# Branch projections of a decoder step as seven block products a pair of tiles, with partial sums copied from a running bank

### What is the reference?

```python
def merge(oa, ob, gm, W):                     # oa, ob: 512 wide, of the two attentions
    pa = oa.reshape(N, L, A_WIDTH) @ W['w_br_a']      # 512 -> 1024
    pb = ob.reshape(N, L, B_WIDTH) @ W['w_br_b']
    g = jax.nn.sigmoid(gm)
    return (g[:, :, 0] * pa + g[:, :, 1] * pb) @ W['w_o']

x = x + merge(oa, ob, gm, W)
x = x + mem_attend(x, mkv, W)                 # needs past memory keys (km) and values (vm)
x = x + conv_ffn(x, buf, W)
```

### What does the change do?

Each pair of output tiles of a branch is treated as a 2 x 2 block product (two tiles of output features, two halves of the columns, two halves of the 512 input features), done in seven products of two matmuls each. Four of them (x1 to x4) add up in one bank, and ScalarE copies the bank out after each; two more (z1, z2) share a bank in the same way; y has its own. The sums of weights are made on GpSimd, the sums of columns and the output quarters on VectorE. Of the eight branch chunks three stay in the ring and five get buffers of their own, loaded by SyncE in advance. Sums and buffers lie where km and vm lie later, so km and vm are now issued by SyncE once the merged rows are complete, behind the load of the fourth W_o chunk.

```diff
+    br_more = at(17016, KD - HELD, KD * P)
+    br_s = at(0, 2, 4, 2, 2 * P)
+    br_t1, br_t2, br_t4 = at(4096, 2, 2, HALF), at(5184, 2, 2, HALF), at(6272, 2, 2, HALF)
...
     def on_sync(sp):
-        for c in range(N_BR + CLOSE_RING, N_ALL):
+        sp.wait_ge(m.v_used, 8)
+        for n in range(HELD, KD):
+            sp.dma_start(br_more[:, n - HELD, :], d["w_close"][N_BR + n:N_BR + n + 1].rearrange("a p k n -> p (a k n)"))\
+                .then_inc(br_in, 16)
+        for n in range(HELD):
+            sp.wait_ge(br_full, br_done("x4" if n == 1 else "y", n // 2, 1))
+            sp.wait_ge(br_sum, SUM0 + 4 * (n // 2 + 1))
+            load_chunk(sp, N_O + n)
+        for c in range(N_O + CLOSE_RING, N_ALL):
             used, value = chunk_used(c - CLOSE_RING)
             sp.wait_ge(used, value)
             load_chunk(sp, c)
             if c == N_O + CLOSE_RING:
                 sp.wait_ge(merged_ready, KD)
+                sp.dma_start(km, d["past_km"].rearrange("n p h t -> p n h t")).then_inc(km_in, 16)
+                sp.dma_start(vm, d["past_vm"].rearrange("n p k f -> p n k f")).then_inc(vm_in, 16)
                 sp.wait_ge(m.stored, 16 * 7)
                 sp.dma_start(mk, d["o_mk"]).then_inc(mk_in, 16)
                 sp.dma_start(mv, d["o_mv"]).then_inc(mk_in, 16)
...
     def on_pool(pool):
+            pool.tensor_tensor(s[:, S1], w21, w22, ALU.add).then_inc(br_sum, 1)
+            pool.tensor_tensor(s[:, S2], s[:, S1], w11, ALU.subtract).then_inc(br_sum, 1)
+            pool.tensor_tensor(s[:, S3], w11, w21, ALU.subtract).then_inc(br_sum, 1)
+            pool.tensor_tensor(s[:, S4], w12, s[:, S2], ALU.subtract).then_inc(br_sum, 1)
...
     def on_act(act):
-        act.dma_start(km, d["past_km"].rearrange("n p h t -> p n h t")).then_inc(km_in, 16)
-        act.dma_start(vm, d["past_vm"].rearrange("n p k f -> p n k f")).then_inc(vm_in, 16)
+        def keep(kind, n, b, to, bank):
+            act.wait_ge(br_full, br_done(kind, n, b))
+            act.copy(to, ps[:, bank, 0:HALF]).then_inc(br_kept, 1)
...
     def on_pe(pe):
-        for n in range(KD):
-            for b in range(2):
-                tile(2 * n + b, [(N_BR + n, 4 * b, 4)], lambda k: m.oa[:, 4 * b + k, :])
+        def br_product(out, w, rhs, begins):
+            for k in range(2):
+                last = pe.matmul(ps[:, out, 0:HALF], w[:, k * P:(k + 1) * P], rhs[:, k, :],
+                                 start=(begins and k == 0), stop=(k == 1), skip_group_check=not begins)
+            last.then_inc(br_full, 1)
...
+        def x2(n):
+            pe.wait_ge(br_sum, SUM0 + 4 * n + 2)
+            pe.wait_ge(br_t, T0 + 2)
+            for b in range(2):
+                pe.wait_ge(br_kept, kept("x1", n, b))
+                br_product(x_bank(n, b), br_s[:, n % 2, S2, b], br_t2[:, b], False)
...
+        x1(0)
+        for n in range(BR_PAIRS):
+            y(n)
+            if n + 1 < BR_PAIRS:
+                x1(n + 1)
+            if n == 0:
+                pe.wait_ge(m.so_out, 20)
+            x2(n)
+            z1(n)
+            x3(n)
+            z2(n)
+            x4(n)
...
     def on_dve(dve):
+        def merge(n, p):
+            t = 2 * n + p
+            rows = br_rows[p]
+            for b in range(2):
+                dve.scalar_tensor_tensor(out=rows[b], in0=sig[:, b * KD + t, :], scalar=1.0, in1=rows[b],
+                                         op0=ALU.add, op1=ALU.mult).then_inc(br_made, 1)
+            dve.wait_ge(br_made, made(f"gated{p}", n, 1))
+            dve.tensor_tensor(merged[:, t, :], rows[0], rows[1], ALU.add).then_inc(merged_ready, 1)
+            dve.wait_ge(merged_ready, t + 1)
+            merged_sums(t)
+
+        for n in range(BR_PAIRS):
...
+            dve.wait_ge(br_made, made("12", n, 1))
+            merge(n, 0)
+            dve.wait_ge(br_kept, kept("x4", n, 1))
+            merge(n, 1)
```

More of the change, by code:

```diff
@@ L335, in project @@
     m.NJOB, m.NVAL = NJOB, NVAL
+    m.spent = ((val_in, 16), (col_full, 1), (mem_summed, KD - 1), (col_ready, 1), (squared, 2 * KD), (summed, KD - 1))
     def root_space(r):
@@ L1978, in finish @@
     low, total, row_group, g_q = at(47904, 2, QT), at(47912, 2, QT), at(47920, 2), at(47922, 1)
-    branch_b = at(36984, NT)
+    BR_PAIRS, HELD = KD // 2, 3
+    br_more = at(17016, KD - HELD, KD * P)
+    br_s = at(0, 2, 4, 2, 2 * P)
+    br_t1, br_t2, br_t4 = at(4096, 2, 2, HALF), at(5184, 2, 2, HALF), at(6272, 2, 2, HALF)
+    one_1, one_2, one_3, one_4 = at(12664, 2, 2, HALF), at(13752, 2, HALF), at(14296, 2, HALF), at(14840, 2, HALF)
+    br_rows = [[at(36984, NT), at(44600, NT)], [at(45144, NT), at(45688, NT)]]
+    branches = m.oa.rearrange("p (b h k) t -> p b h k t", b=2, h=2)
+    br_order = [("x1", 0)]
+    for n in range(BR_PAIRS):
+        br_order += [("y", n)] + ([("x1", n + 1)] if n + 1 < BR_PAIRS else [])
+        br_order += [("x2", n), ("z1", n), ("x3", n), ("z2", n), ("x4", n)]
+    kept_order = [kind for kind in br_order if kind[0] not in ("y", "z2")]
+    made_order = [(what, n) for n in range(BR_PAIRS) for what in ("11", "22", "12", "gated0", "gated1")]
     o_t1, o_t2, o_t4, o_s = at(37528, 4, HALF), at(38616, 4, HALF), at(28280, 4, HALF), \
@@ L2001, in finish @@
     u, c, gate = at(0, 2, 2, CW), at(4 * CW, 2, CW), at(6 * CW, CW)
-    T_O, T_Q, T_M, T_UP, T_DOWN = 16, 24, 28, 36, 80
+    T_O, T_Q, T_M, T_UP, T_DOWN = 0, 8, 12, 20, 64
     N_BR, N_O, N_Q, N_M, N_UP, N_ALL = 16, 24, 32, 36, 40, 84
+    (br_in, IN0), (br_full, FULL0), (br_sum, SUM0), (br_t, T0), (br_kept, KEPT0), (br_made, MADE0) = m.spent
     x_in, past_in = sem("fx_in"), sem("past_in")
@@ L2049, in full, with br_done, kept, made @@
         return t + 1 - KD
+    def br_done(kind, n, b):
+        return FULL0 + 2 * br_order.index((kind, n)) + b + 1
+    def kept(kind, n, b):
+        return KEPT0 + 2 * kept_order.index((kind, n)) + b + 1
+    def made(what, n, b):
+        return MADE0 + 2 * made_order.index((what, n)) + b + 1
+    def br_chunk(n):
+        return ring[:, slot(N_BR + n), :] if n < HELD else br_more[:, n - HELD, :]
+    def br_landed(engine, n):
+        if n < HELD:
+            engine.wait_ge(chunk_in[slot(N_BR + n)], landed(N_BR + n))
+        else:
+            engine.wait_ge(br_in, IN0 + 16 * (KD - HELD))
+    def br_block(n, h):
+        return br_chunk(n).rearrange("p (b h n) -> p b h n", b=2, h=2)[:, :, h, :]
+    def in_ring(c):
+        return c if c < N_BR + HELD else c - (KD - HELD)
+    def slot(c):
+        return in_ring(c) % CLOSE_RING
+    def landed(c):
+        return 16 * (in_ring(c) // CLOSE_RING + 1)
+    Z_BANK, Y_BANK = 2, 4
+    def x_bank(n, b):
+        return (0, 6)[n % 2] + b
     def o_bank(i, j):
@@ L2062, in chunk_used @@
     def chunk_used(c):
-        if c < N_O:
-            return acc_full, 2 * (c - N_BR) + 2
         if c < N_Q:
@@ L2077, in load_chunk @@
     def load_chunk(queue, c):
-        queue.dma_start(ring[:, c % CLOSE_RING, :], d["w_close"][c:c + 1].rearrange("a p k n -> p (a k n)"))\
-            .then_inc(chunk_in[c % CLOSE_RING], 16)
+        queue.dma_start(ring[:, slot(c), :], d["w_close"][c:c + 1].rearrange("a p k n -> p (a k n)"))\
+            .then_inc(chunk_in[slot(c)], 16)
     m.load_chunk = load_chunk
     def on_sync(sp):
-        for c in range(N_BR + CLOSE_RING, N_ALL):
+        sp.wait_ge(m.v_used, 8)
[7 more added lines that the diff above has]
+        for c in range(N_O + CLOSE_RING, N_ALL):
             used, value = chunk_used(c - CLOSE_RING)
@@ L2123, in sum_squares @@
                 pool.tensor_tensor(acc[:, :], acc[:, :], of[:, k, :], ALU.add).then_inc(summed, 1)
+        pool.wait_ge(m.o_dil_full, 2)
+        for n in range(BR_PAIRS):
+            w11, w12 = br_block(2 * n, 0), br_block(2 * n, 1)
+            w21, w22 = br_block(2 * n + 1, 0), br_block(2 * n + 1, 1)
+            s = br_s[:, n % 2]
+            br_landed(pool, 2 * n)
+            br_landed(pool, 2 * n + 1)
+            if n >= 2:
+                pool.wait_ge(br_full, br_done("z2", n - 2, 1))
+            pool.tensor_tensor(s[:, S1], w21, w22, ALU.add).then_inc(br_sum, 1)
+            pool.wait_ge(br_sum, SUM0 + 4 * n + 1)
+            pool.tensor_tensor(s[:, S2], s[:, S1], w11, ALU.subtract).then_inc(br_sum, 1)
+            pool.tensor_tensor(s[:, S3], w11, w21, ALU.subtract).then_inc(br_sum, 1)
+            pool.wait_ge(br_sum, SUM0 + 4 * n + 2)
+            pool.tensor_tensor(s[:, S4], w12, s[:, S2], ALU.subtract).then_inc(br_sum, 1)
         pool.wait_ge(merged_ready, KD)
@@ L2176, in on_act, with keep_first @@
         act.dma_start(row_group[:, :], d["row_group"]).then_inc(rows_in, 16)
-        act.dma_start(vm, d["past_vm"].rearrange("n p k f -> p n k f")).then_inc(vm_in, 16)
+        def keep(kind, n, b, to, bank):
+            act.wait_ge(br_full, br_done(kind, n, b))
+            act.copy(to, ps[:, bank, 0:HALF]).then_inc(br_kept, 1)
+        def keep_first(n):
+            for b in range(2):
+                if n >= 2:
```

(141 more changed lines are left out.)

### Where does the old version spend its time?

One profiled execution on the slowest core, in us unless ns is written; L12 is line 12 of the kernel. 1 busy time (PEld: TensorE's weight loads), 2 busy tenths in 40 slices (PEclk: granted clock), 3 DMA queues, 4 the chain that ended last, 5 costly groups with the idle time before them and its releaser, 6 DMA issues.

```text
span 1270.2 us, 19608 instructions
## 1 busy us (share of the span) xinstructions
PE 1242.2 (98%) x6934; PEld 979.2 (77%) x6934; DVE 668.9 (53%) x1517; ACT 363.6 (29%) x743; POOL 204.0 (16%) x396
## 2 busy tenths in 40 slices
PE   7999999999999999999999999999999999999999
PEld 6788765887877766766788887687888888888887
DVE  3776612585555525124135643339878788873331
ACT  4766741444444422112100015321121212110000
POOL 1000000433334425124000110131000101000000
PEclk9999999899999999999999999999999999999999
DMA  6342314423322689899292311022222222312240
GB/s 227 122 163 67 141 47 178 154 71 98 101 68 86 225 289 353 311 325 333 68 402 96 133 61 40 26 74 70 80 84 83 84 83 83 121 54 92 92 157 18
DMA packets 80868, 170.17 MB, mean 134 GB/s; under 512 B 10529, under 2 KB 48354, under 8 KB 79874
## 3 DMA queue, kind: packets, MB, share of 16 engines
q1 hardware_dynamic: 62962, 110.94, 26.1%
q10 hardware_dynamic: 13648, 47.49, 10.0%
q0 software_dynamic: 4160, 10.49, 2.5%
HBM read 159.07 MB, written 9.81 MB: 133 GB/s over the span
## 4 chain that ended last, share of the span: by engine, by line
PE 91%; DVE 4%; ACT 2%; issue 2%; DMA 1%; POOL 0%; ACTq 0%; DVEq 0%; SPq 0%; POOLq 0%
PE ps L2544 19%; PE ps L2581 11%; PE ps L2323 10%; PE ps L1617 9%; PE ps L491 9%; PE ps L1085 6%; PE ps L2356 4%; PE ps L546 3%; PE ps L1018 2%; PE ps L990 2%; PE ps L1004 2%; PE ps L473 1%; PE ps L2404 1%; PE ps L494 1%; PE ps L531 1%
## 5 line engine op out<-in xcount | busy, mean ns | idle before, releaser
L2544 PE MATMUL ps<-arena 128*128 128x272 f32 x1120 | 257.1, 392 | 0.8 <-DVE arena L2883 0.8
L2544 PEld LDWEIGHTS ps<-arena 128*128 128x128 f32 x1120 | 212.7, 190 | 45.1 <-DVE arena L2883 1.2
L491 PE MATMUL ps<-arena 128*128 128x272 f32 x512 | 122.9, 399 | 6.7 <-DVE arena L606 6.7
L1617 PE MATMUL ps<-arena 128*128 128x272 f32 x512 | 121.8, 395 | 0.5 <-PE ps L1717 0.5
L2581 PE MATMUL ps<-arena 128*128 128x272 f32 x528 | 121.8, 392 | 0.0
L491 PEld LDWEIGHTS ps<-arena 128*128 128x128 f32 x512 | 98.9, 194 | 27.4 <-issue 6.7
L1617 PEld LDWEIGHTS ps<-arena 128*128 128x128 f32 x512 | 95.8, 190 | 26.9 <-issue 8.4
L2581 PEld LDWEIGHTS ps<-arena 128*128 128x128 f32 x528 | 100.3, 190 | 20.7
L1085 PEld LDWEIGHTS ps<-arena 128*128 128x128 f32 x768 | 90.3, 196 | 11.9 <-issue 11.4
L1085 PE MATMUL ps<-arena 128*128 128x128 f32 (+1 forms) x768 | 95.9, 283 | 1.8 <-DVE arena L1212 1.8
L2271 ACT ACTIVATE arena<-arena 128x560 f32<-128x560 f32 x44 | 35.3, 848 | 159.2 <-DVE arena L2898 152.5
(11 more groups left out here) (374 smaller groups left out, 1736.7 us busy)
## 6 DMA issues: line engine op xcount, KB each, us to landing
arena<-in_w_close SPq DMA_DIRECT2D x68, 512.0 KB, 3.5
arena<-in_pages_cmp SPq DMA_DIRECT2D x128, 128.0 KB, 2.2
arena<-in_past_va ACTq DMA_DIRECT2D x6, 2048.0 KB, 11.9
arena<-in_w_down SPq DMA_DIRECT2D x16, 704.0 KB, 6.0
arena<-in_past_ka ACTq DMA_DIRECT2D x6, 1792.0 KB, 11.1
arena<-in_w_close ACTq DMA_DIRECT2D x16, 512.0 KB, 6.3
arena<-in_w_proj SPq DMA_DIRECT2D x15, 512.0 KB, 3.4
arena<-in_pages_ks SPq DMA_DIRECT2D x96, 64.0 KB, 4.2
```

What stands on the lines that cost most here:

```text
L491: last = pe.matmul(ps[:, 2 * (j % 2) + a, 0:HALF], w, h[:, k, a * HALF:(a + 1) * HALF], start=(k == 0), stop=(k == KD - 1))
L1617: last_one = pe.matmul(ps[:, gate_bank(q), 0:HALF], ring[:, n % CLOSE_RING, k * P:(k + 1) * P], m.h[:, k, half * HALF:(half + 1) * HALF], ...
L2544: last = pe.matmul(ps[:, bank(f, i), 0:HALF], w[:, k * P:(k + 1) * P], halved[:, rhs, k, :], start=(k == 0), stop=(k == 3))
```

### What were the times without the change?

| what | before |
|---|---|
| median of 3 runs | 1272.08 us (1269.83 to 1274.61) |
| span of the profiled execution | 1270.2 us |
| PE busy | 1242.2 us (98%) |
| PEld busy | 979.2 us (77%) |
| DVE busy | 668.9 us (53%) |
| ACT busy | 363.6 us (29%) |
| POOL busy | 204.0 us (16%) |
| chain that ended last | PE 91%, DVE 4%, ACT 2%, issue 2%, DMA 1% |
| branch projections (L2323 with `attended`) | 633.97 to 692.64 us |
| W_o products (L2356) | 692.64 to about 744 us |

### Faster or slower?

The edit cost 0.7% of the run time.

The changed kernel takes 1280.11 us, median of five runs (1278.08 to 1284.48), against 1272.08 us (1269.68 to 1274.79, five runs) before: a ratio of 1.007, 95% interval 1.0049 to 1.0091, some 8 us slower.

The account below looks back on a forecast made before the run. The prediction took TensorE to bound the stage. It summed -7.3 us of removed work, +3 for the last merge and +9 for the late chunk to about +5, perhaps one more for small waits: 1277.5 us, range 1267 to 1285.

Parts of the forecast that it names:

- Main cause: W_o: the fifth weight chunk waits behind km and vm in SyncE's queue, stalling TensorE about 9 us.
- The strongest way to the other side: W_o: the fifth chunk only shares bandwidth with the large transfers, the stall vanishes, and the time is about 1268 us.
- The term that was mis-sized: W_o, third pair: TensorE stalls about 9 us, the chunk landing about 38 us in and wanted at about 29.
- Removed work: Branch projections: 112 matmuls issued, 16 fewer at 0.459 us each, 7.3 us less.
- such small waits: Branch projections: small unplanned waits between the short products add perhaps 1 us.
- No long stall between the short products: Branch projections: a copied bank is wanted again about 2.75 us later, so no long stall inside the stage.
- VectorE's load: Branch projections: VectorE has some 8 to 10.5 us of work per pair, against 12.85 us of TensorE.
- The wait for the last merge: End of branch projections: the last pair's merge starts only after its fourth product sum; W_o products wait about 3 us.

### Why was the prediction right, and where it was too small?

**Main cause, as forecast.** The change makes the branch projections cheaper and the kernel slower, because it moves two transfers of 4,096 KB (km and vm) into the queue that feeds W_o its weight chunks, ahead of the fifth. That chunk landed 37.9 us after W_o's start; it was wanted 27.8 us after, and TensorE stood idle for 10.1 us. The prediction had it landing at about 38, wanted at 29, with a pause of 9. (It had the chunk issued 11 us into W_o; it was issued 21.55 us in, because SyncE's issue of an earlier load lasted 8.74 us. The landing was right all the same, since the bytes issued ahead of it set it.) With the transfers alone moved in the old kernel, it went from 1271.55 to 1284.55 us; with them issued by ScalarE in the changed kernel, on another queue, it took 1268.05 us, under the 1271.55 of the kernel before, although the transfers still ran at 408 to 422 GB/s beside the same products. So it was order, not bandwidth, and not the short products. The strongest way to the other side that was named, a chunk that only shares the bandwidth, at about 1268 us, did not happen in the change itself, but is what the run with km and vm on ScalarE's queue showed, at 1268.05 us. There the chunk shared the bandwidth, took 14.5 us to land and came in time, though with little to spare.

The Trainium skill, "DMA: Bandwidth & Descriptors", section "Queues, rings and completion order", says that descriptors are consumed in ring order on each transfer engine, and that SyncE and ScalarE each own one ring on all of them. The trace agrees: a 512 KB load issued behind km and vm took 24.2 us to land, and the three landed in the order of their issue.

**The term that was mis-sized: the pause costs more than its length.** The prediction counted the pause as about 9 us and nothing more. The granted clock fell to half (1.2 GHz) while TensorE was idle, and the first 24 records behind the pause took 8.17 us in place of 5.50: 2.67 us that no term held. With 22 filler matmuls put into the pause the clock stayed at 1.00 and they took 5.61. The Trainium skill, "TensorE: Matmul & The Clock Gate", section "What's actually happening", calls the throttled state the default, which activity releases; the trace agrees, with 0.50 in the idle stretch and 0.95 to 1.00 from 727 us, some 5 us after the products resumed.

**Removed work: right.** 16 of 128 matmuls less were put at 7.3 us; from the first branch product to W_o's first it was 58.67 us before and 51.81 after, 6.86 less. The rest, about 0.45 us, is a wait for the third branch chunk with a slow step behind it; the prediction had allowed about 1 us for such small waits.

**No long stall between the short products: right.** ScalarE's 40 copies took 0.39 us each, and a bank copied out was wanted again some 2.75 us later; TensorE was idle for 0.20 us in the stage. What came out otherwise is VectorE's load: the prediction gave it 8 to 10.5 us of work a pair, and it was busy for 11.1 to 12.4 of the 12.8 us. Part of that was left out: VectorE and GpSimd get in each other's way. A sum of two tiles of 544 columns takes 0.72 us alone and up to 1.67 beside GpSimd's weight sums. This did not reach TensorE, because GpSimd's last weight sum ends at 665.01 us and the last pair's merge starts at 682.96. "SBUF — State Buffer" of the Trainium skill, section "SBUF: two separate sides", has such operations of the two engines take turns on a shared pair of ports. The trace agrees: from 630 to 640 us the two engines start by turns, 1.05 to 1.17 us apart, and each operation lasts 2.2 to 2.4 us, where GpSimd's take 1.27 alone.

**The wait for the last merge: there, but not for the reason given; put at 3 us, measured 2.07.** The prediction had the last pair's merge start only after the pair's fourth product sum. Only the second of its two tiles needs that sum. The first was merged from 682.96 us, 1 us before W_o's first product, and the second started at 686.17, 1.58 us after the fourth sum was copied out at 684.59: it waited for VectorE, which was still at the first.

**The sum.** Forecast -7.3 + 3 + 9 = +5 us; measured in the profiled executions -6.86 + 2.07 + 10.10 + 2.67 = +7.98 of the 8.07 us by which the two stretches grew, and +8.0 by the medians. The forecast of 1277.5 us lacks chiefly the clock: the errors of its three other terms, +0.4, -0.9 and +1.1 us, cancel to +0.6, which is luck. The outcome, 0.7% slower, is one to which it gave a chance of 0.42, a little less than the 0.46 for a change within 0.5%.

### What carries over to other kernels?

When a change needs a buffer, ask which transfers had to move for it, into which queue, and what small load stands behind them: 8 MB at some 410 GB/s is a wall of 20 us and more, whoever waits behind it. Large loads that are wanted late belong on a queue that carries nothing wanted early; they still take bandwidth from it, and here a chunk of 512 KB took 14.5 us to land beside them. To a pause of TensorE add the slow products behind it: here 2.6 us on 10.

### What did the runs show that was not expected?

The issuing engine is held as well: SyncE's issue of a 512 KB load behind km and vm lasted 8.74 us, where its issues of weight chunks have a median of 0.33 us. With km and vm in the same place in the old kernel, and with the filler, that issue lasted 8.74 and 8.64 us. The kernel before had shown the like on ScalarE, whose issue of an 88 KB load behind km lasted 4.64 us.

The clock can fall after much shorter waits. With km and vm on ScalarE's queue, W_o's two waits for the last merge (1.04 and 0.63 us of idle time, both between 690.2 and 692.6 us) were followed by a granted clock of 0.50 from 694 to 696 us, at a cost of about 1.8 us; in the changed kernel the same two waits, 1.02 and 0.63 us, left it at 1.00. One execution of each was profiled, so how often it happens stays open.
